# Sums of squares on VectorE, and the norm's root applied to the results of the up projection

### Which function is being tuned?

```python
h = x
for i in range(DEPTH):                       # 2 hybrid layers, each begins with a norm of x
    h = hybrid_layer(h, c, i, ...)           # ends with x + gate * (mixed @ w_out)
...
def rmsnorm(x, g):
    xf = x.astype(jnp.float32)
    y = xf * lax.rsqrt(jnp.mean(xf * xf, axis=-1, keepdims=True) + EPS)
    return y.astype(x.dtype) * g

def conv_ffn(h, w_up, conv_w, conv_b, w_down):
    up, gv = jnp.split(h @ w_up, 2, axis=-1)          # w_up: 1024 x 5632
    up = causal_dwconv(up, conv_w, conv_b)            # 3 taps along the tokens, a bias
    return (jax.nn.gelu(up) * gv) @ w_down
...
x = x + jnp.concatenate([y_gla, y_s5, y_rg], axis=-1) @ w_out[l]
h = rmsnorm(x, mlp_norm[l])
x = x + conv_ffn(h, w_up[l], mlp_conv_w[l], mlp_conv_b[l], w_down[l])
```

### What was edited?

The sum of squares of norms 1, 2 and 3: VectorE adds the squares of tiles 0 to 6 to one another, and TensorE sums over partitions twice (that total, and the squares of tile 7) in place of eight times. For norm 3, `x` times the norm's gain (without the root) is split into parts during `out2`, the way up is multiplied from it, the sums are put behind its first weight tile, and VectorE multiplies by the root (`r3`) when it takes the `up` tiles out of PSUM (ScalarE did this copy) and once more on the gelu's result ahead of the product with `gv`. Buffers of norm 3 and of the feed forward part are laid out anew. `RING` is 2, as the number of buffers was.

```diff
@@ -294,14 +297,17 @@
         qk_rows = [qk[:, j, :] for j in range(4)]
         ix_places = [sb(f"ix_place{j}", T0 + 4 * j, [P, S]) for j in range(2)]
 
-        gg = sb("gg", 6.25, [P, FT, S])
-        up = [sb(f"up{j}", 94.25 + 4.125 * j, [P, S + FFN_CONV - 1]) for j in range(2)]
-        cv = [sb(f"cv{j}", 102.5 + 4 * j, [P, S]) for j in range(2)]
+        h3 = [sb(n, kb, [P, DT, S], F32R) for n, kb in (("h3_hi", 6.25), ("h3_lo", 78.5))]
+        sq3, r3 = sb("sq3", 38.25, [P, 2, S]), sb("r3", 115, [P, S])
+        gg_parts = [sb("gg0", H0, [P, 16, S]), sb("gg1", 38.25, [P, FT - 16, S])]
+        gg = [gg_parts[t // 16][:, t % 16, :] for t in range(FT)]
+        up = [sb(f"up{j}", kb, [P, S + FFN_CONV - 1]) for j, kb in enumerate((74.375, 62.25))]
+        cv = [sb(f"cv{j}", 66.375 + 4 * j, [P, S]) for j in range(2)]
         cw, wd = sb("cw", 110.5, [P, FT, 4]), sb("wd", 111, [P, 2, HALF])
-        xl = sb("xl", H0, [P, DT, S])
-        wd3 = [sb(n, kb, [P, 2, HALF], F32R) for n, kb in (("wd_hi", H0 + 32), ("wd_lo", H0 + 36))]
-        gg3 = [sb(n, kb, [P, 2, S], F32R) for n, kb in (("gg_hi", H0 + 40), ("gg_lo", H0 + 48))]
-        dsq, total, dr = sb("dsq", H0 + 56, [P, 2, S]), sb("total", W0, [P, S]), sb("dr", W0 + 4, [P, S])
+        xl = sb("xl", 6.25, [P, DT, S])
+        wd3 = [sb(n, kb, [P, RING, HALF], F32R) for n, kb in (("wd_hi", W0 + 8), ("wd_lo", W0 + 16))]
+        gg3 = [sb(n, kb, [P, RING, S], F32R) for n, kb in (("gg_hi", 78.5), ("gg_lo", 94.5))]
+        dsq, total, dr = sb("dsq", 62.25, [P, 2, S]), sb("total", W0, [P, S]), sb("dr", W0 + 4, [P, S])
 
...
 
+        def squares(n):
+            return sq3 if n == 3 else sq
+
+        def roots(n):
+            return r3 if n == 3 else r
+
         def act_square(n, t):
             if n == 0:
                 act.wait_ge(*x_in[t].by("norm"))
             else:
                 act.wait_ge(*added.by(n - 1, t))
             if t >= 2:
-                act.wait_ge(*summed.by(n, t - 2))
-            fn(sq[:, t % 2, :], x[:, t, :], ACT.Square).then_inc(*squared.done(n, t))
+                act.wait_ge(*(totaled.by(n, max(t - 2, 1)) if n else summed.by(n, t - 2)))
+            fn(squares(n)[:, t % 2, :], x[:, t, :], ACT.Square).then_inc(*squared.done(n, t))
...
+        def dve_total(n, t):
+
+            if t:
+                dve.wait_ge(*squared.by(n, t))
+                if t > 1:
+                    dve.wait_ge(*totaled.by(n, t - 1))
+                sums, of = roots(n)[:, :], squares(n)
+                tt(sums, of[:, 0, :] if t == 1 else sums, of[:, t % 2, :], ALU.add).then_inc(*totaled.done(n, t))
+
+        def pe_sums(n):
+
+            claim_wide(6)
+            pe.wait_ge(*totaled.by(n, DT - 2))
+            mm_wide(6, full, mean_d[:, :], roots(n)[:, :], True, False)
+            pe.wait_ge(*squared.by(n, DT - 1))
+            mm_wide(6, full, mean_d[:, :], squares(n)[:, (DT - 1) % 2, :], False, True).then_inc(*summed.done(n, DT - 1))
+            free_wide(6, newtoned.by(n, "n1"))
+
         def act_root(n):
             act.wait_ge(*summed.by(n, DT - 1))
-            rsqrt(r[:, :], wide(6), rooted, n).then_inc(*rooted.done(n, "r"))
+            rsqrt(roots(n)[:, :], wide(6), rooted, n).then_inc(*rooted.done(n, "r"))
 
         def dve_root(n):
             dve.wait_ge(*rooted.by(n, "r"))
-            newton(r[:, :], sq[:, 0, :], wide(6), newtoned, n).then_inc(*newtoned.done(n, "r"))
+            newton(roots(n)[:, :], squares(n)[:, 0, :], wide(6), newtoned, n).then_inc(*newtoned.done(n, "r"))
             dve.wait_ge(*newtoned.by(n, "r"))
 
 
...
@@ -1540,13 +1570,11 @@
                 if t:
                     pe_tile(first + t, 2 * (t % 2), g3, OUT_K)
                 free_wide(2 * (t % 2), added.by(l, t))
-                if t:
-                    pe_sum(l + 1, t - 1)
                 if l + 1 < LAYERS:
                     pe_mod(l + 1, t)
                 elif t >= DT - 2:
                     pe_s5_turn(t - DT + 2)
-            pe_sum(l + 1, DT - 1)
+            pe_sums(l + 1)
 
         def act_out1(l):
             first = tile_at[("out1", l)]
@@ -1572,6 +1600,8 @@
                     *g_parted.done(l, k))
             params = dve_s5_params() if l + 1 == LAYERS else iter(())
             for t in range(DT):
+                if t:
+                    dve_total(l + 1, t - 1)
                 if l + 1 < LAYERS:
                     dve_mod(l + 1, t)
                 dve.wait_ge(*x_in[t].by("res", l))
...
@@ -2413,39 +2443,46 @@
             sp.wait_ge(*g_parted.by(2, 2))
             sp_residual(2, lambda t: x_all[2, t], "res")
             for t in range(DT):
-                if t + 2 < DT:
-                    sp_tile(out2_tile(t + 2))
+                sp_tile(out2_tile(t + 2))
                 sp.wait_ge(*added.by(2, t))
                 sp.e.dma_start(x_all[3, t], x[:, t, :]).then_inc(*x_out[t].done(3))
-            sp_tile(out2_tile(DT))
-            sp_tile(out2_tile(DT + 1))
             sp.e.dma_start(cw[:, :, :], A["mlp_conv"].rearrange("t p k -> p t k")).then_inc(*cw_in.done("all"))
 
         def pe_out2():
             for t in range(DT):
                 pe_tile(out2_tile(t), 2 * (t % 2), g3, OUT2_K, (lambda k: g_parted.by(2, k)) if t == 0 else None)
                 free_wide(2 * (t % 2), added.by(2, t))
-                if t:
-                    pe_sum(3, t - 1)
-            pe_sum(3, DT - 1)
 
         def act_out2():
             act_mixed(OUT2_K[6:])
-            for t in range(DT):
-                if t + 1 < DT:
-                    act_tile(out2_tile(t + 1))
+            for t in range(DT + 1):
+                act_tile(out2_tile(t + 1))
                 if t:
                     act_square(3, t - 1)
-            act_square(3, DT - 1)
+                    act_up_input(t - 1)
+
+
+        def act_up_input(t):
+            fn(h3[0][:, t, :], x[:, t, :], ACT.Copy, scale=v2("mlp_norm", neg2)[:, t:t + 1]).then_inc(*h_hi_done.done(3, t))
+
+        def dve_up_input(t):
+            dve.wait_ge(*h_hi_done.by(3, t))
+            stt(h3[1][:, t, :], x[:, t, :], v2("mlp_norm", neg2)[:, t:t + 1], h3[0][:, t, :].bitcast(F32), ALU.mult,
+                ALU.subtract).then_inc(*h_done.done(3, t))
 
         def dve_out2():
             dve_mixed(OUT2_K[3:])
-            for t in range(DT):
-                if t + 1 < DT:
-                    dve_tile(out2_tile(t + 1))
-                dve.wait_ge(*x_in[t].by("res", 2))
-                dve.wait_ge(*projected.by(out2_tile(t)))
-                tt(x[:, t, :], wide(2 * (t % 2)), x[:, t, :], ALU.add).then_inc(*added.done(2, t))
+            for t in range(DT + 1):
+                if 0 < t < DT:
+                    dve_total(3, t - 1)
+                if t:
+                    dve.wait_ge(*added.by(2, t - 1))
+                    dve_up_input(t - 1)
+                dve_tile(out2_tile(t + 1))
+                if t < DT:
+                    dve.wait_ge(*x_in[t].by("res", 2))
+                    dve.wait_ge(*projected.by(out2_tile(t)))
+                    tt(x[:, t, :], wide(2 * (t % 2)), x[:, t, :], ALU.add).then_inc(*added.done(2, t))
 
 
         def up_tile(j):
...
@@ -2466,21 +2505,17 @@
         def pe_up():
             for j in range(N_UP):
                 T = up_tile(j)
-                pe_tile(T, 2 * (j % 4), h, range(DT), (lambda k: h_done.by(3, k)) if j == 0 else None)
-                free_wide(2 * (j % 4), evicted.by(T) if j % 2 == 0 else ffn_dve.by("gg", j // 2))
+                pe_tile(T, 2 * (j % 4), h3, range(DT), (lambda k: h_done.by(3, k)) if j == 0 else None)
+                free_wide(2 * (j % 4), ffn_dve.by("gg" if j % 2 else "up", j // 2))
+                if j == 0:
+                    pe_sums(3)
 
         def act_up():
             for j, (kind, t) in enumerate(UP_TILES):
                 T = up_tile(j)
-                if j + 1 < N_UP:
+                if 0 < j < N_UP - 1:
                     act_tile(T + 1)
-                if kind == "up":
-                    if t >= 2:
-                        act.wait_ge(*ffn_dve.by("conv", t - 2, 2))
-                    else:
-                        act.wait_ge(*gla_set.by("up", t))
-                    evict_to(T, 2 * (j % 4), up[t % 2][:, FFN_CONV - 1:], ACT.Copy).then_inc(*evicted.done(T))
-                else:
+                if kind == "gv":
                     act.wait_ge(*ffn_dve.by("conv", t, 2))
                     fn(cv[t % 2][:, :], cv[t % 2][:, :], ACT.Gelu_apprx_tanh).then_inc(*ffn_act.done("gelu", t))
 
@@ -2488,19 +2523,28 @@
             dve.wait_ge(*cw_in.by("all"))
             for j, (kind, t) in enumerate(UP_TILES):
                 T = up_tile(j)
-                if j + 1 < N_UP:
+                if 0 < j < N_UP - 1:
                     dve_tile(T + 1)
                 a, c = up[t % 2], cv[t % 2][:, :]
                 if kind == "up":
-                    dve.wait_ge(*evicted.by(T))
+                    if t < 2:
+                        dve.wait_ge(*gla_set.by("up", t))
```

(44 more changed lines are left out.)

### What did one profiled run look like?

How to read it: one execution, slowest core, us unless ns; L and a number is a source line. 1 busy time by engine, 2 the same in 40 slices (tenths; PEclk the granted TensorE clock), 3 DMA queues, 4 the chain that set the end, 5 groups by cost and what they waited for, 6 DMA issues and landing times.

```text
span 3275.7 us, 40066 instructions
## 1 busy us (share of the span) xinstructions
PE 3045.4 (93%) x16688; PEld 2503.2 (76%) x16688; DVE 1737.6 (53%) x2567; ACT 1160.0 (35%) x2027; POOL 388.0 (12%) x330
## 2 busy tenths in 40 slices
PE   5999999899998999998999997999788999999996
PEld 3998877787776988877787775776566888887885
DVE  8124367767665133577767536998544323333344
ACT  2222466663313122557653313134322111212232
POOL 0042023421000160024410000000000000000000
PEclk8999999899999999998999998999699999999998
DMA  5111100000242111100000121010032111112112
GB/s 230 47 45 49 51 30 1 1 1 14 99 160 74 51 45 39 51 21 1 1 14 15 69 77 46 31 49 16 1 109 71 45 52 52 45 48 81 49 45 74
DMA packets 50852, 163.91 MB, mean 50 GB/s; under 512 B 8416, under 2 KB 12016, under 8 KB 48624
## 3 DMA queue, kind: packets, MB, share of 16 engines
q1 hardware_dynamic: 50672, 161.36, 14.0%
HBM read 144.56 MB, written 16.78 MB: 49 GB/s over the span
## 4 chain that ended last, share of the span: by engine, by line
PE 77%; DVE 11%; ACT 9%; issue 2%; DMA 2%; POOL 0%; SPq 0%; DVEq 0%; ACTq 0%; POOLq 0%
PE ps L360 71%; PE ps L375 5%; ACT e L378 3%; DVE at_nm L945 3%; ACT pt L378 1%; DVE acc_mod L387 1%; DMA wa<-ada 1%; DVE pt L1035 1%; ACT stk L378 1%; DVE x L387 0%; DVE stk L387 0%; DVE na_s L938 0%; ACT na_k L378 0%; DVE na_q L387 0%; DVE na_kl L387 0%
## 5 line engine op out<-in xcount | busy, mean ns | idle before, releaser
L378 ACT ACTIVATE w_hi<-w_raw 128x1024 fp32r<-128x1024 f32 (+3 forms) x155 | 150.5, 971 | 840.3 <-PE ps L360 815.0
L381 DVE TENSOR_TENSOR w_lo<-w_raw,w_hi 128x1024 fp32r<-128x1024 f32 (+3 forms) x155 | 176.5, 1139 | 435.1 <-ACT w_hi L378 434.8
L360 PE MATMUL ps<-h_hi,w_hi 128*128 128x512 f32 x1040 | 329.7, 399 | 45.5 <-DVE h_lo L381 22.7
L360 PE MATMUL ps<-w_hi,h_hi 128*128 128x512 f32 (+3 forms) x1024 | 356.5, 348 | 2.5 <-ACT lat_sq L378 1.7
L378 ACT ACTIVATE e<-ps,at_nm 128x1024 f32<-128x1024 f32 x224 | 249.5, 1114 | 302.4 <-DVE at_nm L945 277.8
L360 PE MATMUL ps<-w_lo,h_hi 128*128 128x512 f32 (+3 forms) x1024 | 353.7, 345 | 0.0
L360 PE MATMUL ps<-w_hi,h_lo 128*128 128x512 f32 (+3 forms) x1024 | 353.5, 345 | 0.0
L945 DVE TENSOR_REDUCE at_nm<-ps 128x1 f32<-128x1024 f32 x224 | 268.1, 1215 | 108.5 <-PE ps L360 107.3
L360 PE MATMUL ps<-h_lo,w_hi 128*128 128x512 f32 x1040 | 323.6, 393 | 0.0
L360 PE MATMUL ps<-h_hi,w_lo 128*128 128x512 f32 x1040 | 323.3, 392 | 0.0
L360 PE MATMUL ps<-stk,stk 96*128 96x512 f32 x832 | 260.3, 432 | 24.7 <-ACT stk L378 14.2
(11 more groups left out here) (355 smaller groups left out, 5163.1 us busy)
## 6 DMA issues: line engine op xcount, KB each, us to landing
wa<-ada SPq DMA_DIRECT2D x16, 1536.0 KB, 7.2
w_raw<-w_up SPq DMA_DIRECT2D x44, 512.0 KB, 3.4
w_raw<-w_out SPq DMA_DIRECT2D x24, 512.0 KB, 4.3
x_all<-x SPq DMA_DIRECT2D x24, 512.0 KB, 2.9
wd<-w_down SPq DMA_DIRECT2D x44, 256.0 KB, 2.5
na_bias<-na_bias SPq DMA_DIRECT2D x12, 768.0 KB, 4.1
x<-xT SPq DMA_DIRECT2D x16, 512.0 KB, 7.2
w_raw<-w_g SPq DMA_DIRECT2D x16, 512.0 KB, 3.4
```

The source lines that it names most:

```text
L360: return pe.e.matmul(out, lhsT, rhs, start=start, stop=stop)
L378: return act.e.activation(out, in_, func, **kw)
L381: return dve.e.tensor_tensor(out, a, b, op)
```

### What were the times without the change?

| | before |
|---|---|
| time, median of 3 runs | 3279.44 us |
| the profiled execution: time, span | 3277.48 us, 3275.7 us |
| TensorE matmuls busy | 3045.4 us (93%) |
| VectorE busy | 1737.6 us (53%) |
| ScalarE busy | 1160.0 us (35%) |
| chain of work that ended last | TensorE 77%, VectorE 11%, ScalarE 9% |
| mean granted TensorE clock | 0.957 of full speed |

### What was expected?

TensorE was taken to bound the kernel where the change acts, except at the handover, where it waits for the norm. Terms of 26 (out2 and handover), 10 and 7 us summed to 43 us, for 3237 us, range 3226 to 3251.

### Did it help?

The edit saved 1.3% of the run time.

The changed kernel takes 3238.94 us (median, 3235.43 to 3239.03) against 3279.65 us before: a ratio of 0.9873, with a 95% interval of 0.9855 to 0.989. It is 40.7 us faster; 3237 us had been forecast.

A forecast was written before the change was run, and what follows sets the result against it.

The forecast's parts named there:

- A sum of squares costs TensorE 1.7 us per tile of x: In out2, four records of a sum hold TensorE about 1.7 us; tiles repeat every 12.65 us, 10.95 without a sum.
- Ten us from layer 0's output projection and seven from layer 1's: In out1: six sums go in layer 0, 10 us; sums 0 to 4 in layer 1, 8.6, less 1.7 given back.
- The handover gives 16.6 us less about 1 us of new wait: From out2 to the way up: 31.0 us lose 16.6; TensorE then waits about 1 us at the third weight tile.
- VectorE's added work in the way up stays hidden: Past the handover, VectorE gains some 2.4 us per pair of tiles against 22 us of TensorE, which should stay hidden.
- The feared case of 2.4 us exposed per pair of tiles: VectorE's longer chain delays every weight tile: 2.4 us of 22 pairs appear, 53 us against 43 gained, for 3290 us.
- Six sums gone from `out2`, 10.3 us: In out2, norm 3 puts six sums of squares behind tiles 1 to 6 on TensorE; 10.3 us go.

### Why was the prediction right, and where a term was wrong?

The forecast was 3237 us, in a range of 3226 to 3251, and the kernel took 3238.94 us, from 3279.65. It added up four terms: six sums of squares gone from the mixers' output projection `out2` (10.3 us), a shorter handover from there to the way up (16.6 less 1), and 10 and 7 us from the output projections `out1` of the two layers. Three of the four held; the first was 6 us too large. That the whole came within 2 us of the forecast is therefore in part luck, as the end of this part shows.

**The main cause: TensorE lost work and waits that lay on its own path, at two independent places.** One is the float32 sums of squares that stood between the weight tiles of the output projections; VectorE now adds seven tiles of squares and TensorE sums twice. With this done in `out1` of the two layers alone, the kernel took 3257.78 us against 3279.85 (ratio 0.9922 to 0.9951), and the two `out1` stretches became 16.8 us shorter. The other is the handover from `out2` to the way up, where TensorE had waited for the norm; with the root applied to the way up's results and all sums left on TensorE, the kernel took 3260.62 us (0.9925 to 0.9961), and the stretch from the last tile of `out2` to the end of the way up became 16.5 us shorter. The two medians together are 41.3 us less and the full change 40.7, but that they match proves little: neither of the two takes the sums out of `out2`, which gave another 4.3 us in the traces, and each median is known to some 5 us only. The causes rest on the two intervals and on the traced stretches.

**A sum of squares costs TensorE 1.7 us per tile of x: right.** In `out2` tiles came every 12.65 us with a sum between them and every 10.88 without, 1.77 less. In the handover, at full clock, two matmuls of 512 columns on float32 operands take 1.71 us (the total's sum starts at 2486.58, the next at 2488.29), 0.85 each, against 10.88 / 48 = 0.227 us for one on float32r parts. The Trainium skill, in "FP8 and Floating Point Precision", TensorE Precision Notes, says that true float32 takes four passes through the array; the trace's factor of 3.8 over a matmul on float32r parts comes close to that.

**Ten us from layer 0's output projection and seven from layer 1's: right, 9.6 and 6.7, the second with two errors that nearly cancel.** In layer 0, VectorE had 6.00 us of idle time per tile and kept 3.02 with the new add. In layer 1, the forecast was 8.6 us for five sums, nothing for those that filled TensorE's waits for the transposes, and 1.7 us given back for the total's sum behind the last transposes. The five gave 8.9 (first to seventh add, 74.13 us before and 65.28 after), and the eighth tile came 1.1 us sooner as well. But from the eighth add to the root it took 3.2 us more: TensorE had idled 4.94 us before the last transposes, the granted clock was 0.50 behind that, and the total's sum held TensorE for 3.41 us in place of 1.71. The forecast had priced it at full clock.

**The handover gives 16.6 us less about 1 us of new wait: right.** The whole of the handover and way up became 16.5 us shorter. TensorE had idled 10.96 us and then multiplied the first weight tile at VectorE's pace; from the end of `out2` to the second weight tile (2494.90 to 2525.60) the mean granted clock was 0.78. After the change it multiplies through, and the new wait at the third weight tile is 1.07 us, while the root, the first result and its taps, and a weight split stand in a row on VectorE.

**VectorE's added work in the way up stays hidden: right.** From its first product on, the way up takes 456.21 us with that work and 456.96 without. The groups of 440 us of the changed kernel's way up (line, engine, operation, count, busy us and mean ns of one, then idle time before and what ended it):

```profile
L366 PE MATMUL ps<-h_hi,w_hi 128*128 128x512 f32 x648 | 199.5, 389 | 0.0
...
L387 DVE TENSOR_TENSOR up<-ps,r 128x1024 f32<-128x1024 f32 x21 | 25.7, 1225 | 176.8 <-PE ps L366 176.8
L387 DVE TENSOR_TENSOR cv<-cv,r 128x1024 f32<-128x1024 f32 x20 | 24.5, 1225 | 0.0
L387 DVE TENSOR_TENSOR gg<-ps,cv 128x1024 f32<-128x1024 f32 x20 | 24.5, 1225 | 77.5 <-PE ps L366 77.5
```

The two multiplications by the root cost 1.225 us each, and VectorE still waits for TensorE. The feared case of 2.4 us exposed per pair of tiles did not come. The Trainium skill gives (N+151)/0.96 ns for a float32 `tensor_tensor` add of N elements, checked there at 512 and 2048 ("VectorE: DVE Perf Modes", the section on the TRN2 errata). For 1024 elements an estimate by that page is 1224 ns; these multiplications, one of them out of PSUM, agree with 1225.

**Six sums gone from `out2`, 10.3 us: the sums went, but only 4.3 us were gained. This is the term that failed.** The step took `out2`'s tiles as equal and did not look at its third one. There the weight tile arrives late, since 4 MB of residual were queued ahead of it with the DMA engines at 380 GB/s. Before the change that cost TensorE 2.01 us, for a square that ScalarE computed behind the late tile. The change put the norm's input ahead of the weight split in VectorE's program, and that input waits for ScalarE's square and copy; the wait became 5.71 us, the granted clock fell, and the tile behind it ran at a granted clock of 0.81 and took 13.79 us in place of 10.9. With the weight split first, the same work left a wait of 1.65 us and a tile of 11.27 us at clock 1.00, and `out2` took 78.09 us in place of 84.67. With the tile read ahead of the residual it took 76.16 us with no wait at all, and the kernel 3231.03 us. So late arrival and order together made the loss; either cure takes most of it away. The six sums alone were not tried; with all sums on TensorE and only the root moved `out2` took 89.87 us, 5.2 more than with the full change and the same late tile.

The parts account for 9.6 + 6.7 + 4.3 + 16.5 = 37.2 us of the 38.6 us between the two spans. That is 6 us short of the 43 that the forecast added up. The 1.4 us left, and the 2 us by which the medians lie further apart than the spans, are within what the rest of the program varies by: 2467.9 to 2472.7 us over six traces. They belong to no term of the forecast, and they brought the time closer to it.

### What carries over to other kernels?

On a TensorE bound path, a cheap looking reduction by matmul is priced at its operand type: eight float32 sums per norm cost 13.7 us, and an engine with idle time per tile can add the tiles first and leave two. A norm's scale per token commutes with the projection behind it, so the projection can start without the root, and the root is wanted only when the first result is taken out of PSUM.

When work is added to an engine that also prepares the next weight tile, put the preparation first in its program: new work that waits for a third engine held up the weights here in the one tile where they came late, and the steady tiles did not show it. Look for the one tile that follows a burst of reads.

### What did the runs show of the hardware that had not been expected?

A wait of TensorE can cost more than its length, because the granted clock can fall in it. In the changed kernel's third tile of `out2` the clock was 1.00 for the first 4 us of a wait of 5.71, fell to 0.50 before it ended, and was 0.81 on average over the next 13.79 us, so part of that stretch ran at 1.2 GHz in place of 2.4; one tile took 2.9 us more than the 10.88 at full clock. Behind 1.65 us of idle time the clock was 1.00. The same shows at the end of layer 1's `out1`: behind 4.94 us of idle time a sum of squares took 3.41 us at a clock of 0.50, in each of the four kernels with totals there, against 1.71 us at full clock. The Trainium skill says in "TensorE: Matmul & The Clock Gate", What's actually happening, that the throttled clock is the default and activity releases it; the trace of the changed kernel agrees, with a clock that fell while TensorE waited and was back at 1.00 while it multiplied.

The mixers between layer 1's root and `out2`, in code that no edit touched, took 424.9 us in the trace of the kernel before, 426.0 with the root later alone, and 427.9 or 428.0 in each of the four kernels with totals in `out1`, so these 3 us are steady and not spread. In the last 75 to 78 us of them the granted clock was 0.68 before and 0.65 in the changed kernel, over the same 170 TensorE records. Whether the shift of TensorE's work in time causes this was not tried; the cause stays open.
